# The mixers' norm as a product with a diagonal of roots, and no warm-up products between the layers

## The diff under test

VectorE no longer scales the tile of 1024 features. It scales the 128x128 identity by the roots, into `root_diag`, and TensorE multiplies each block of x by that diagonal: x as the stationary operand and the diagonal as the moving one give x transposed, with each token's column times its root. The product is a plain one and takes the place of the transpose. The 20 warm-up products ahead of layer 1's norm are left out. The other warm-ups stay.

```diff
-        xn, at = cut(0, TT, D)
+        root_diag, _ = cut(0, TT, P)
+        at = TT * D
...
-        WARM = {"mix norm": 20, "router": 20, "places": 4, "rows": 34}
+        WARM = {"router": 20, "places": 4, "rows": 34}
...
         def norm_pe(pe, l):
-            if l:
-                keep_warm(pe, WARM["mix norm"], 3 * l)
             for t in range(TT):
                 pe.wait_ge(S["scaled"], TT * nth(l, "mix") + t + 1)
                 for k in range(KT):
-                    last = pe.transpose(bank[2 * t + k // 4][:, (k % 4) * P:(k % 4 + 1) * P],
-                                        xn[:, t, k * P:(k + 1) * P], ident)
+                    last = pe.matmul(bank[2 * t + k // 4][:, (k % 4) * P:(k % 4 + 1) * P],
+                                     x[:, t, k * P:(k + 1) * P], root_diag[:, t, :], start=True, stop=True)
...
-                eng.tensor_scalar(xn[:, t, :], x[:, t, :], rstd[:, t:t + 1], None, ALU.mult).then_inc(
+                eng.tensor_scalar(root_diag[:, t, :], ident, rstd[:, t:t + 1], None, ALU.mult).then_inc(
                     S["scaled"], 1)
```

## What the kernel has to compute

```python
def rms_norm(x, gain):
    xf = x.astype(jnp.float32)
    y = xf * lax.rsqrt(jnp.mean(xf * xf, axis=-1, keepdims=True) + NORM_EPS)
    return (y * gain.astype(jnp.float32)).astype(x.dtype)

for layer in range(DEPTH):
    h = rms_norm(x, norm_mix[layer])          # the norm that is changed
    x = x + mixer(h, w_in, ...)               # starts with proj = h @ w_in
    h = rms_norm(x, norm_ffn[layer])
    x = x + hierarchical_moe(h, ...)
```

## Where the time went without the edit

| what | us |
|---|---|
| median of 3 timed runs | 734.02 |
| lowest and highest of them | 725.30, 735.44 |
| the profiled execution | 730.24 |
| its span in the profile | 728.4 |
| TensorE busy with products | 686.1 (94%) |
| VectorE busy | 254.8 (35%) |
| ScalarE busy | 167.6 (23%) |

### Its profile

The page is one execution under the profiler, slowest core; times in us unless marked ns, Lnnn a source line. Parts: engine busy times, 40 slices in busy tenths (PEclk is TensorE's granted clock), DMA queues, the critical chain, the costliest instruction groups (busy, mean ns, idle before and its releaser), DMA issues.

```text
span 728.4 us, 10880 instructions
## 1 busy us (share of the span) xinstructions
PE 686.1 (94%) x4510; PEld 390.5 (54%) x4510; DVE 254.8 (35%) x707; ACT 167.6 (23%) x364; POOL 70.8 (10%) x58
## 2 busy tenths in 40 slices
PE   8999898889979999997999899999999889999996
PEld 5464455545733333435888688876654644333332
DVE  2127677423531111103444854333351522111101
ACT  3011444431102121213323341211111201221111
POOL 0001013000110000000001321201230011000000
PEclk9999999999999999999999999999999989999999
DMA  8979433002549999999215060060033729999971
GB/s 297 290 204 389 147 116 116 1 1 90 204 147 395 395 395 395 393 394 385 100 29 203 1 233 2 3 232 2 1 120 141 258 89 336 396 396 396 393 303 60
DMA packets 77026, 153.80 MB, mean 211 GB/s; under 512 B 13488, under 2 KB 15152, under 8 KB 76848
## 3 DMA queue, kind: packets, MB, share of 16 engines
q1 hardware_dynamic: 74096, 142.60, 54.3%
q0 software_dynamic: 2880, 10.49, 3.9%
HBM read 149.94 MB, written 3.15 MB: 210 GB/s over the span
## 4 chain that ended last, share of the span: by engine, by line
PE 77%; DMA 10%; DVE 6%; ACT 3%; issue 2%; SPq 1%; POOL 0%; DVEq 0%; ACTq 0%; POOLq 0%
PE bank L667 14%; PE bank L1081 11%; PE bank L1869 9%; DMA ring<-in_w_expert_in 7%; PE bank L690 6%; PE bank L652 5%; PE bank L1137 4%; PE bank L1203 4%; PE bank L1227 4%; PE bank L2034 4%; PE bank L644 2%; ACT work L1772 1%; DMA work<-token_rows,slot_token 1%; DMA ring<-in_w_in_even 1%; PE bank L1092 1%
## 5 line engine op out<-in xcount | busy, mean ns | idle before, releaser
L667 PE MATMUL bank<-ring,work 128*64 128x512 f32 x512 | 116.7, 609 | 5.9 <-DMA ring<-in_w_expert_in 3.0
L1081 PE MATMUL bank<-hT,ring 128*128 128x256 f32 x384 | 90.0, 389 | 2.5 <-DVE work L1414 2.5
L667 PEld LDWEIGHTS bank<-ring,work 128*64 128x64 f32 x512 | 39.4, 141 | 81.1 <-issue 81.1
L1869 PE MATMUL bank<-ring,hT 128*128 128x512 f32 (+1 forms) x192 | 80.0, 571 | 1.3 <-DMA ring<-in_w_in_even 1.3
L1081 PEld LDWEIGHTS bank<-hT,ring 128*128 128x128 f32 x384 | 72.5, 193 | 14.2 <-DVE work L1414 3.4
L878 DVE TENSOR_TENSOR work<-work,bank 128x256 f32<-128x256 f32 x16 | 6.7, 421 | 202.7 <-ACT work L463 202.7
L690 PE MATMUL bank<-ring,work 128*64 128x512 f32 x256 | 58.5, 598 | 1.4 <-ACT work L465 1.4
L1869 PEld LDWEIGHTS bank<-ring,hT 128*128 128x128 f32 x192 | 36.1, 193 | 37.9 <-issue 34.7
L652 PE MATMUL bank<-work 128*128 128x512 f32 x112 | 50.4, 592 | 0.0
L371 POOL TENSOR_TENSOR rstd<-rstd,const 128x1 f32<-128x1 f32 (+4 forms) x14 | 20.1, 1438 | 264.9 <-DVE rstd L361 257.1
L469 ACT ACTIVATE work<-bank 128x512 f32<-128x512 f32 x32 | 19.1, 597 | 88.0 <-PE bank L690 88.0
(11 more groups left out here) (310 smaller groups left out, 808.5 us busy)
## 6 DMA issues: line engine op xcount, KB each, us to landing
ring<-in_w_expert_in SPq DMA_DIRECT2D x32, 2048.0 KB, 18.8
ring<-in_w_expert_out SPq DMA_DIRECT2D x16, 2048.0 KB, 18.8
ring<-in_w_in_odd SPq DMA_DIRECT2D x8, 2048.0 KB, 19.5
ring<-in_w_in_even SPq DMA_DIRECT2D x5, 2048.0 KB, 10.4
ring<-in_w_out_even SPq DMA_DIRECT2D x2, 2048.0 KB, 15.4
ring<-in_w_out_odd SPq DMA_DIRECT2D x2, 2048.0 KB, 8.5
token_rows<-work POOLq DMA_DIRECT2D x4, 512.0 KB, 4.1
const<-in_tables SPq DMA_DIRECT2D x1, 1135.0 KB, 10.2
```

The costliest lines, as they stand in the source:

```text
L667: done = pe.matmul(bank[2][halves[e], :], picked[:, kt, halves[e]], by_k(slots[e])[:, kt, :], start=(kt == 0), stop=(kt == KT - 1))
L1081: last = pe.matmul(bank[b % 2][:, 0:T], by_k(n % SLOTS)[:, k, p * P:(p + 1) * P], hT[:, k, :], start=(k == 0), stop=(k == KT - 1))
L1869: last = pe.matmul(bank[t][:, 0:w], hT[:, k, t * P:(t + 1) * P], by_k(s)[:, k, 0:w], start=(k == 0), stop=(k == KT - 1))
```

## Expected

TensorE was taken to set the end between the layers; removing 3.77 us of warm-ups, less slower products, leaves 2.3 to 2.6 us. 734.0 - 2.5 gives about 731.5; predicted 731 us, 8 in 10 between 726 and 735.

## Timing with the edit

The kernel now needs 0.75% more time.

| | before | changed |
|---|---|---|
| median | 728.99 us (20 runs) | 735.25 us (20 runs) |
| lowest to highest | 724.67 to 735.44 | 731.50 to 739.21 |
| profiled execution | 730.24 | 734.57 |
| span in the profile | 728.4 | 732.7 |

The ratio is 1.0075, with a 95% interval from 1.0051 to 1.0099: a small loss, but one that the measurement resolves. The forecast was 731 us and a gain of 2.5. One of these 32 executions (735.34 us) and one of the second experiment's 12 (740.30 us) lie more than 1.5% above the fastest of their kernel and are left out of the ratios and mean clocks.

A forecast was written before the change was run, and what follows sets the result against it.

The forecast's parts named there:

- moves up as a whole: Behind layer 1's norm, the delta-rule stage's TensorE and VectorE chain starts earlier by what the norm saves, 2.3 to 2.6 us.
- TensorE starts when the first diagonal is ready: Layer 1's norm: diagonals ready at about 336.95 and 338.1, TensorE starting on the first at 337.0.
- The norm's products: Layer 1's norm: 16 real products take about 3.5 us instead of 1.75, ending at about 340.6 to 340.9.
- The warm-ups "absorbed" a clock drop: Before layer 1's norm: warm-ups ran at 0.61 granted clock; without them the same drop falls on the 16 real products.
- The second clock drop: Behind the small products between the layers: granted clock 0.56 over 347.15 to 351, taken as unchanged, only earlier.
- Layer 0 gains nothing: Layer 0's norm: no gain, as the first projection waits for its weights until 12.44 and the norm ends before.
- The way to 736 us: Strongest opposite case: clock drops over layer 0's first projection (up to 1.7 us) and longer between layers; slower by over 2%: 0.01.

The follow-up runs named there:

- these 32 executions: The kernel before, unchanged, timed again beside a batch of the follow-up runs; median 727.54 us (32 runs).
- the second experiment: The kernel before with 12 products, 24 instructions, added in a branch never taken; 733.74 us (12 runs), ratio 1.0078.
- the first experiments: Follow-up runs with never-executed products added to the changed kernel (116; 729.86 us) or the kernel before (12; 733.74 us), among others; the kernel before was timed beside them.

## Review

### Why the prediction was wrong

It forecast 731 us with a range of 726 to 735, and a gain of 2.5 us; the changed kernel took 735.25, 0.75% more than before. The forecast started from 734.02, the median of three runs; over 20 runs the kernel before takes 728.99, so the forecast of the gain missed by more (2.5 less against 6.3 more) than that of the time. The main cause is where TensorE's code stands, not what it computes. Behind the norm the change moved the code by 24 instructions. That code comes behind the branch of layer 0's experts, and in pieces. A piece of code, loaded over a DMA queue for instructions, now ends at the last of the 128 small products of the two gates, which follow the norm; TensorE comes there before the next piece can be used and stands still for 2.31 us, and the clock falls over the stop and the 5 us behind it (0.55 and 0.52 granted). The load ahead of the stop's end starts 12.72 us after the last expert product and takes 1.1 us; TensorE goes on after 15.08 us. With the code moved back by products in a branch that is never taken, the changed kernel took 729.86 us, ratio 1.0019 [0.9987, 1.0052]. With the code of the kernel before moved by the same 24 instructions and nothing else, it took 733.74 us, ratio 1.0078 [1.0038, 1.0119], with a stop of 2.30 us at the same product.

Point by point:

- **What stands behind the norm "moves up as a whole", so the time saved in the norm is saved in all. This step failed.** The prediction had no term for the arrival of TensorE's own code. After the last expert product TensorE jumps over code that isn't executed, and its code then comes in pieces. "Code in place" means here that the ends of the pieces fall on the same instructions behind the norm as in the kernel before; "put back" and "moved" are by products in a branch that is never taken. In the traces the stops end at nearly the same times after the last expert product, in us, whatever instruction stands there:

| kernel | stops behind | until |
|---|---|---|
| before, without warm-ups, code in place | 12th small product | 8.82 |
| changed, code put back | 12th small product | 9.03 |
| before, code moved by 88 | 5th warm-up | 8.86 |
| changed | 127th small product | 15.08 |
| before, code moved by 24 | 127th small product | 15.12 |

  The kernel before reached its own first end (behind the 12th small product) at about 9.1 us, and the second lay, by the same count, some 12 products into the projection, which it reached at about 16.3 us (an estimate: 11 projection products stand in the 3.85 us behind 347.15), after the 15.1 at which it could be passed, so without a stop. At the first end it had next to no slack: a faster norm could only wait sooner. With only the warm-ups left out and the code in place, the kernel before waited 1.98 us at the first end and took 734.45 us, ratio 1.0086 [1.0047, 1.0124].

- **TensorE starts when the first diagonal is ready, 2.3 us after the last expert product.** Wrong: the first diagonal was ready after 2.28 us, but TensorE started after 3.04. In all eight traces, whatever comes first there, it starts 2.99 to 3.06 us after the last expert product; in the changed kernel the first load of code lands after some 1.5 us. So the 3.00 us of idle time before were no wait for data, and an earlier diagonal saves none of it.

- **The norm's products.** I took 16 a layer at the pace of the transposes, 3.5 us at the lower clock, and an end 5.9 to 6.2 us after the last expert product. There are 32: a plain f32 product is issued twice, a transpose once. They took 5.32 us in layer 1 (0.70 granted) and 3.78 us in layer 0 at full clock, against 1.75 us for 16 transposes. They ended after 8.36 us. The count could be read in the profile before the change: the projection that makes 24 blocks of 8 products stood in the page as x384, not x192. This mis-sized term and the late start ate the gain, but the doubled products did not make the loss: with them, the warm-ups and the code in place, the time was 728.82 us, ratio 0.9997 [0.9958, 1.0036].

- **The warm-ups "absorbed" a clock drop, and it falls on real products without them.** Right as far as it goes: 0.70 granted over the norm's products. But I counted the warm-ups' 3.77 us as time on the path. They lay ahead of the first end of a piece: without them, with the transposes, TensorE stood still there for 1.98 us. And the clock behind them was part of what they bought: without them 116 small products took 6.07 us, against 3.56 in the changed kernel with its code put back. That comparison rests on one trace of each.

- **The second clock drop "unchanged, only earlier".** Wrong in the changed kernel, where it lasted some 6.9 us instead of 3.4 (estimates from the granted clock) and the 48 projection products took 12.84 us instead of 12.24. With the code put back and no stop they took 12.24 again.

- **Layer 0 gains nothing.** Right in the number: its first 48 projection products ended at 33.38 instead of 33.31. The reason held no longer: the norm's 32 instructions there ended at 12.78, behind the weights at 12.44, and set the start of the projection.

- **The way to 736 us** that the prediction named (a clock drop over the first projection, and a longer one between the layers) comes near the measured time, in part by luck. The first projection lost nothing (20.60 us for 48 products, 20.87 before), and the longer drop between the layers went with the stop, which that way did not have.

The 3.35 us between the last expert product and the 48th projection product are accounted for: 2.31 for the stop, 0.60 for those 48 products, 0.27 for the later start of the small products and 0.17 for the one left behind the stop. The medians differ by about 6 us, and the interval of the ratio allows 3.7 to 7.2. What goes beyond 3.35 was not located. The clock differs from one execution to the next in layer 0's mixer too: the changed kernel's mean granted clock over its 20 runs is 0.975, that of the kernel before, in 31 runs beside the first experiments, 0.982. In those 31 runs the time falls by some 5.8 us for each 0.01 of mean clock, and the longer drop between the layers makes only about 0.002 of the difference, so the other 0.005 would be worth nearly 3 us (an estimate from these runs). Whether the change has a hand in that part stays open, as does the 1.0046 of the run with the change in layer 1 alone, whose trace shows no stop of more than 0.07 us between the layers behind the start of the norm.

The Trainium skill, "Runtime: NRT & Kernel Launch", section "Instruction fetch mechanics", says that an engine's instructions are refilled in blocks of 16 KiB, 256 instructions, and that a taken branch to code outside what is loaded stalls until it is fetched. The traces agree: loads of 16.5 KB, a stop of 3.00 us behind the branch in the kernel before, and ends of pieces that move by the very number of instructions that the code was moved by. The section also says that crossing a block's end is mostly hidden. Behind this branch it was not: stops of 2.31 us in the changed kernel, and of 4.56 us in the kernel before with its code moved by 88 instructions, were measured, and the measurement decides.

### What to carry to other kernels

Where the profile shows TensorE idle with the releaser "issue" soon behind a branch or a loop, look at the code before the data: work ahead of the next arrival of code can be free, and making it faster can move nothing. An edit that adds or removes instructions moves the piece ends in the code behind it, so test it once more with the code put back by never-executed instructions; otherwise you may take its position for its merit. And count instructions, not calls: replacing a transpose by an f32 product doubled them here.

### What the runs showed of the hardware that I had not expected

- Behind the branch, with the DMA engines full of weights (share 1.05), code arrived so that its first two piece ends could be passed 8.8 to 9.0 us and 15.1 us after the last expert product, in five executions of different kernels; a sixth, with the change in layer 1 alone, passed the second at 15.2. The loads start some 0.4, 6.4 and 12.7 us after the last expert product and take 1.1 us each (one execution, with the warm-ups put back into the changed kernel, has the third at 13.5). The 128 small products use up 256 instructions in 3.9 us, so they outrun this; projection products, 0.22 us each at full clock, met the second end with a stop of 0.07 us at most. Whether the loads come so far apart because the weights fill the DMA engines was not tried.
- Moving the code of the kernel before by 24 instructions, with nothing else changed, cost 0.78%, as much as the whole change.
- An f32 product of 128x128 by 128 columns took 0.118 us per instruction at full clock (3.78 us for 32), and a transpose 0.109 (1.75 us for 16): the pace is nearly the same, the number is not.
- Products that do useful work can take the place of warm-ups: with 32 products, no warm-ups and the code in place, 116 small products ran at full pace (0.031 us each); with 16 transposes they ran at 0.052. Each is one trace.
